# A streaming-encoder layer: sums of squares folded in fp32 ahead of the ones-matmul, and the mixer as one stream beside the second feed-forward

**Profiler page.** One profiled execution on the slowest core, in us unless ns is written; L12 is line 12 of the kernel. 1 busy time (PEld: TensorE's weight loads), 2 busy tenths in 40 slices (PEclk: granted clock), 3 DMA queues, 4 the chain that ended last, 5 costly groups with the idle time before them and its releaser, 6 DMA issues.

```text
span 5321.2 us, 85284 instructions; the slowest of 8 cores (5283.1 to 5321.2 us)
## 1 busy us (share of the span) xinstructions
PE 4887.9 (92%) x30680; PEld 2642.7 (50%) x30680; DVE 1957.9 (37%) x3798; ACT 2092.4 (39%) x3301; POOL 341.3 (6%) x353
## 2 busy tenths in 40 slices
PE   5599999999999999699997889999999999999998
PEld 2244644444444444455554655555555555555553
DVE  1123342332223222444442544344444434434442
ACT  1112222222222222564543554544555455455541
POOL 1010000000000000110000010100101000010000
PEclk9799999999999999799998999999999999999999
DMA  9845334151111114244556645445455444544544
GB/s 149 123 76 76 74 72 80 54 109 47 40 40 40 48 48 132 67 123 136 152 120 147 169 127 142 123 131 154 114 145 145 123 132 142 153 116 141 148 117 127
DMA packets 397531, 585.59 MB, mean 110 GB/s; under 512 B 64576, under 2 KB 247616, under 8 KB 384320
## 3 DMA queue, kind: packets, MB, share of 16 engines
q1 hardware_dynamic: 373104, 519.05, 34.3%
q0 software_dynamic: 24016, 61.09, 9.0%
HBM read 546.55 MB, written 118.12 MB: 125 GB/s over the span
## 4 chain that ended last, share of the span: by engine, by line
PE 79%; DMA 8%; ACT 4%; DVE 4%; issue 3%; SPq 1%; another core or an unknown queue 1%; POOL 0%; DVEq 0%; ACTq 0%; POOLq 0%
PE ps L722 76%; PE ps L1080 2%; DMA hm<-sqA 2%; DVE X L1203 2%; ACT L508 1%; DMA rgu<-wguB 1%; DMA stk<-cu 1%; DMA cu<-U 1%; DMA slab<-wad 1%; DMA rdn<-wddB 1%; DMA V5T<-v5d 1%; SPq L1073 1%; DVE hT L704 1%; DVE hT L708 1%
## 5 line engine op out<-in xcount | busy, mean ns | idle before, releaser
L722 PE MATMUL ps<-hT,rgu 128*128 128x512 bf16 (+2 forms) x5984 | 1382.6, 385 | 174.8 <-DVE hT L708 74.8
L722 PE MATMUL ps<-hT,Wgu 128*128 128x512 bf16 (+2 forms) x5984 | 1280.2, 373 | 60.4 <-DVE aT L850 39.6
L722 PEld LDWEIGHTS ps<-hT,rgu 128*128 128x128 bf16 x5984 | 596.6, 101 | 822.7 <-issue 294.6
L722 PEld LDWEIGHTS ps<-hT,Wgu 128*128 128x128 bf16 x5984 | 584.8, 99 | 707.0 <-issue 80.7
L722 PE MATMUL ps<-aT,rdn 128*128 128x512 bf16 (+2 forms) x2992 | 649.4, 370 | 9.4 <-DMA rdn<-wddB 9.1
L722 PE MATMUL ps<-aT,Wd 128*128 128x512 bf16 (+2 forms) x2992 | 640.1, 371 | 7.1 <-DMA Wd<-wdd 7.1
L850 DVE TENSOR_TENSOR aT<-ps,sgA 128x512 bf16<-128x512 f32 (+2 forms) x374 | 249.5, 667 | 938.3 <-PE ps L722 731.8
L849 ACT ACTIVATE sgA<-ps 128x512 bf16<-128x512 f32 (+2 forms) x374 | 216.0, 578 | 859.3 <-PE ps L722 711.8
L508 ACT ACT_TABLE_LOAD x366 | 469.6, 1283 | 144.2 <-PE ps L722 63.4
L722 PE MATMUL ps<-hTm,Win 128*128 128x256 bf16 (+1 forms) x4224 | 505.5, 271 | 1.2 <-DVE U L1049 0.7
L1190 DVE TENSOR_TENSOR aT<-ps,sg 128x512 bf16<-128x512 f32 (+2 forms) x374 | 249.0, 666 | 663.1 <-PE ps L722 605.5
(11 more groups left out here) (108 smaller groups left out, 3179.9 us busy)
## 6 DMA issues: line engine op xcount, KB each, us to landing
rgu<-wguB SPq DMA_DIRECT2D x748, 256.0 KB, 3.4
rdn<-wddB SPq DMA_DIRECT2D x272, 352.0 KB, 3.1
stk<-cu SPq DMA_DIRECT2D x496, 71.0 KB, 3.4
X<-x SPq DMA_DIRECT2D x32, 1024.0 KB, 9.1
XA<-xd SPq DMA_DIRECT2D x15, 2048.0 KB, 9.1
x<-XA SPq DMA_DIRECT2D x30, 1024.0 KB, 4.0
yd<-X SPq DMA_DIRECT2D x30, 1024.0 KB, 3.9
hTm<-hm SPq DMA_DIRECT2D x32, 512.0 KB, 4.4
```

The costliest lines, as they stand in the source:

```text
L722: x = e.matmul(o, lhsT=l, rhs=r, start=start and i == 0, stop=stop and i == len(pairs) - 1)
```

**Timings so far.**

| what | before |
|---|---|
| time, median of 3 runs | 5325.4 us (5307.48 to 5806.46) |
| profiled execution: its own time, span | 5322.78 us, 5321.2 us |
| spans of the 8 cores | 5283.1 to 5321.2 us |
| busy PE, PEld | 4887.9 us (92%), 2642.7 us (50%) |
| busy DVE, ACT, POOL | 1957.9 us (37%), 2092.4 us (39%), 341.3 us (6%) |
| mean granted TensorE clock of the profiled core | 0.960 of full speed |
| chain that ended last: PE, DMA, ACT, DVE, issue | 79%, 8%, 4%, 4%, 3% |
| the matmul helper's line (L722) in that chain | 76% |

**Reference program.**

```python
x = x + 0.5 * gt1 * swiglu(modulate(x, ffn1_g, sh1, sc1), ffn1_wg, ffn1_wu, ffn1_wd)
z_lx, z_lg, z_cv, z_cg = split(modulate(x, mix_g, sh2, sc2) @ w_in)
lru_out = rg_lru(causal_dwconv4(z_lx), ...) * gelu(z_lg)
v = silu(layer_norm(causal_dwconv31(z_cv * sigmoid(z_cg)), cm_ln_g, cm_ln_b))
merged = concat(rms_norm(lru_out, out_g_lru), rms_norm(v, out_g_conv)) @ w_out
x = x + gt2 * merged
x = x + 0.5 * gt3 * swiglu(modulate(x, ffn2_g, sh3, sc3), ffn2_wg, ffn2_wu, ffn2_wd)
y = rms_norm(x, final_g)
# rg_lru: a = exp(log_a); b = sqrt(1 - a*a) * (i * y); h = a * h + b
```

**Change tried.** The squares are written in fp32 and added on VectorE before one product with the ones. Where the sum runs over 1024 channels (`sumsq`, and the end of the mixer tile) the fp32 sum is split into two bf16 parts, and both are multiplied; inside the mixer (`fold`, `foldsq`, and the norm of the recurrent group) one bf16 sum is multiplied. Four exponentials per mixer tile become one Square. The mixer tiles become one generator that runs ahead along a curve of targets; hp2 is issued per mixer tile, while the down product of the feed-forward tile before is issued. The second feed-forward takes its outputs from four PSUM banks instead of three; its last norm shares bank 6 with the norms of the mixer.

```diff
-    def sumsq(x, k, n, bank, sq):
-        q = sq[k % len(sq)]
+    def sumsq(x, k, n, bank, acc, tmp, hi, lo):
+        q = tmp[k % len(tmp)] if k else acc
         S.add('act', lambda e: e.activation(out=q[:, 0:n], in_=x, func=AF.Square))
-        mmg(PS[bank][:, 0:n], [(ones[:], q[:, 0:n])], k == 0, k == 7)
+        if k:
+            S.add('dve', lambda e: e.tensor_tensor(out=acc[:, 0:n], in0=acc[:, 0:n], in1=q[:, 0:n], op=ALU.add))
+        if k == 7:
+            twosum(acc[:, 0:n], hi[:, 0:n], lo[:, 0:n], lambda: bank[:, 0:n])
+
+    def twosum(acc, hi, lo, out):
+        S.add('dve', lambda e: e.tensor_copy(out=hi, in_=acc))
+        S.add('dve', lambda e: e.tensor_tensor(out=lo, in0=acc, in1=hi, op=ALU.subtract))
+        mmg(out, [(ones[:], hi), (ones[:], lo)])
...
+    hb = [S.sb("hb%d" % i, [128, MN], BF16, UOFF + 512 * i) for i in range(2)]
...
-        return PS[nf[0] % 3]
+        return PS[(0, 1, 2, 7)[nf[0] % 4]]
...
+        def fold(q, out):
+            S.add('dve', lambda e: e.tensor_tensor(out=fb[:, :, 0:nt], in0=q[:, 0:2, 0:nt], in1=q[:, 2:4, 0:nt], op=ALU.add))
+            S.add('dve', lambda e: e.tensor_tensor(out=out[:, 0:nt], in0=fb[:, 0, 0:nt], in1=fb[:, 1, 0:nt], op=ALU.add))
+
+        def foldsq(V, out):
+            for z, T in ((0, fa), (2, fb)):
+                S.add('act', lambda e, z=z, T=T: e.activation(out=T[:, :, 0:nt], in_=V[:, z:z + 2, 0:nt], func=AF.Square))
+            S.add('dve', lambda e: e.tensor_tensor(out=fa[:, :, 0:nt], in0=fa[:, :, 0:nt], in1=fb[:, :, 0:nt], op=ALU.add))
+            S.add('dve', lambda e: e.tensor_tensor(out=out[:, 0:nt], in0=fa[:, 0, 0:nt], in1=fa[:, 1, 0:nt], op=ALU.add))
...
-        for c in range(4):
-            S.add('act', lambda e, c=c: e.activation(out=TI[:, c, 0:nt], in_=TR[:, c, 0:nt], func=AF.Exp,
-                                                     scale=der[:, c, 2:3], bias=der[:, c, 2:3]), bat=bt)
...
+        S.add('act', lambda e: e.activation(out=TI[:, :, 0:nt], in_=TR[:, :, 0:nt], func=AF.Square), bat=bt)
...
-        mmg(lambda: z1[:, 0:nt], [(ones[:], YL[:, c, 0:nt]) for c in range(4)])
+        S.add('dve', lambda e: e.tensor_tensor(out=TR[:, 0:2, 0:nt], in0=TR[:, 0:2, 0:nt], in1=TR[:, 2:4, 0:nt], op=ALU.add))
+        S.add('dve', lambda e: e.tensor_tensor(out=YL[:, 0, 0:nt], in0=TR[:, 0, 0:nt], in1=TR[:, 1, 0:nt], op=ALU.add))
+        mmg(lambda: z1[:, 0:nt], [(ones[:], YL[:, 0, 0:nt])])
...
-        S.add('dve', lambda e: e.tensor_copy(out=vb[:, :, 0:nt], in_=V[:, :, 0:nt]))
-        S.add('act', lambda e: e.activation(out=vq[:, :, 0:nt], in_=V[:, :, 0:nt], func=AF.Square))
         z2 = Bank('s')
-        mmg(lambda: z2[:, 0:nt], [(ones[:], vb[:, c, 0:nt]) for c in range(4)])
-        mmg(lambda: z2[:, 256:256 + nt], [(ones[:], vq[:, c, 0:nt]) for c in range(4)])
+        fold(V, hb[0])
+        foldsq(V, hb[1])
+        mmg(lambda: z2[:, 0:nt], [(ones[:], hb[0][:, 0:nt])])
+        mmg(lambda: z2[:, 256:256 + nt], [(ones[:], hb[1][:, 0:nt])])
...
-            mmg(lambda: z4[:, 0:nt], [(ones[:], q2[:, 0, :]), (ones[:], q2[:, 1, :])], h == 0, h == 3)
+            q = fb if h else fa
+            S.add('act', lambda e, h=h, q=q: e.activation(out=q[:, :, 0:nt], in_=X[:, 2 * h:2 * h + 2, off:off + nt], func=AF.Square))
+            if h:
+                S.add('dve', lambda e: e.tensor_tensor(out=fa[:, :, 0:nt], in0=fa[:, :, 0:nt], in1=fb[:, :, 0:nt], op=ALU.add))
+        S.add('dve', lambda e: e.tensor_tensor(out=rsX[:, off:off + nt], in0=fa[:, 0, 0:nt], in1=fa[:, 1, 0:nt], op=ALU.add))
+        twosum(rsX[:, off:off + nt], hb[0][:, 0:nt], hb[1][:, 0:nt], lambda: z4[:, 0:nt])
...
-            sumsq(X[:, m, 0:nt], m, nt, 7, sq2)
-        rstd(rsY[:, 0:nt], PS[7][:, 0:nt], D)
+            sumsq(X[:, m, 0:nt], m, nt, zz, rsY, tq2, sq2[0], sq2[1])
+        rstd(rsY[:, 0:nt], lambda: zz[:, 0:nt], D)
...
-        merge(ffn2(t), [mixer(i) for i in mixes[t + 1]] if t + 1 < NF else [], 0.9)
-        if t + 1 < NF:
-            merge(hp2(t + 1), [], 1.0)
+    knots = []
+    x = -X0[0] * 0.25
+    m = 0
+    for t in range(NF):
+        knots.append((x, m + len(mixes[t])))
+        m += len(mixes[t])
+        x = sum(X0[:t]) + X0[t] * (2 + KNOT) / 3
...
+    def follow(ops, xa, xb):
+        for i, o in enumerate(ops):
+            x = xa + (xb - xa) * i / len(ops)
+            while mdone[0] < len(mx) and mpos() < target(x):
+                mstep()
+            while not S.fits_banks(o):
+                mstep()
+            S.put(o)
...
+        follow(r, xa, xm)
+        n = len(r2)
+        for i, o in enumerate(r2):
+            while pend:
+                for h in pend.pop(0):
+                    S.put(h)
+            follow([o], xm + (xb - xm) * i / n, xb)
```

More of the change, by code:

```diff
@@ L736, in build_program @@
     rs1 = LA("rsA", [128, NT], F32)
+    tq1 = [S.sb("tqA", [128, NT], F32, W0 + LA.off - 2048 - 3072)]
+    tq0 = [S.sb("tqB%d" % i, [128, NT], F32, W0 + ACT0 + 8192 + i * 2048) for i in range(4)]
     slab1 = [LA("slab%d" % i, [128, 4, 128], BF16) for i in range(2)]
@@ L757, in stats1 @@
         for k in range(8):
-            sumsq(XA[t % 2][:, k, 0:n], k, n, 6, sq1)
+            sumsq(XA[t % 2][:, k, 0:n], k, n, PS[6], rs1, tq0 if t == 0 else tq1, sq1[2], sq1[1])
         rstd(rs1[:, 0:n], PS[6][:, 0:n], D)
@@ L860, in build_program @@
             resid(X[:, m], p, 0, m, segs_of(c0, nt))
-            sumsq(X[:, m, 0:nt], m, nt, 7, sq1)
+            sumsq(X[:, m, 0:nt], m, nt, PS[7], rs1, tq1, sq1[2], sq1[1])
             if m % 4 == 3:
@@ L882, in build_program @@
     U = LB("U", [128, 4, MN], BF16)
+    UOFF = W0 + LB.off - 2048
     tC = LB("tC", [128, 2, MN], F32)
+    fb = LB("fb", [128, 2, MN], F32)
     stk = [LB("stk%d" % i, [128, 4, MN + 28], BF16) for i in range(2)]
@@ L886, in build_program @@
     assert LB.off <= 90112, LB.off
-    vb = LB("vb", [128, 4, MN], BF16)
-    vq = LB("vq", [128, 4, MN], BF16)
+    fa = LB("fa", [128, 2, MN], F32)
+    hb = [S.sb("hb%d" % i, [128, MN], BF16, UOFF + 512 * i) for i in range(2)]
     RS = [LB("RS%d" % i, [128, MN], F32) for i in range(3)]
@@ L901, in build_program @@
     sq2 = [LB("sq2_%d" % i, [128, NT], BF16) for i in range(2)]
+    tq2 = [S.sb("tq2", [128, NT], F32, W0 + LB.off - 2048)]
     rsX = LB("rsX", [128, NT], F32)
@@ L1031, in mixer @@
         S.add('pool', lambda e: e.tensor_tensor(out=GL[:, :, 0:nt], in0=TI[:, :, 0:nt], in1=GL[:, :, 0:nt], op=ALU.mult))
-        S.add('act', lambda e: e.activation(out=YL[:, :, 0:nt], in_=GL[:, :, 0:nt], func=AF.Square))
+        S.add('act', lambda e: e.activation(out=TR[:, :, 0:nt], in_=GL[:, :, 0:nt], func=AF.Square))
         z1 = Bank('s')
-        mmg(lambda: z1[:, 0:nt], [(ones[:], YL[:, c, 0:nt]) for c in range(4)])
+        S.add('dve', lambda e: e.tensor_tensor(out=TR[:, 0:2, 0:nt], in0=TR[:, 0:2, 0:nt], in1=TR[:, 2:4, 0:nt], op=ALU.add))
+        S.add('dve', lambda e: e.tensor_tensor(out=YL[:, 0, 0:nt], in0=TR[:, 0, 0:nt], in1=TR[:, 1, 0:nt], op=ALU.add))
+        mmg(lambda: z1[:, 0:nt], [(ones[:], YL[:, 0, 0:nt])])
         rstd(RS[0][:, 0:nt], lambda: z1[:, 0:nt], DL)
@@ L1103, in mixer @@
             S.add('act', lambda e, c=c: e.activation(out=V[:, c, 0:nt], in_=V[:, c, 0:nt], func=AF.Silu, scale=vs(c, 40), bias=vs(c, 41)))
-        S.add('act', lambda e: e.activation(out=vq[:, :, 0:nt], in_=V[:, :, 0:nt], func=AF.Square))
         z3 = Bank('s')
-        mmg(lambda: z3[:, 0:nt], [(ones[:], vq[:, c, 0:nt]) for c in range(4)])
+        foldsq(V, hb[0])
+        mmg(lambda: z3[:, 0:nt], [(ones[:], hb[0][:, 0:nt])])
         rstd(RS[1][:, 0:nt], lambda: z3[:, 0:nt], DL)
@@ L1123, in mixer @@
                 resid(X[:, m, off:off + nt], lambda p=p, m=m: p[:, 256 * (m % 2):256 * (m % 2) + nt], 1, m, segs)
-            q = sq2[h % 2]
-            q2 = q[:].rearrange("p (c n) -> p c n", c=2)[:, :, 0:nt]
-            S.add('act', lambda e, h=h, q2=q2: e.activation(out=q2, in_=X[:, 2 * h:2 * h + 2, off:off + nt], func=AF.Square))
-            mmg(lambda: z4[:, 0:nt], [(ones[:], q2[:, 0, :]), (ones[:], q2[:, 1, :])], h == 0, h == 3)
+            q = fb if h else fa
[4 more added lines that the diff above has]
+        twosum(rsX[:, off:off + nt], hb[0][:, 0:nt], hb[1][:, 0:nt], lambda: z4[:, 0:nt])
         rstd(rsX[:, off:off + nt], lambda: z4[:, 0:nt], D)
@@ L1130, in mixer, with mixed, hp2 @@
         return P, L, C, E
[L1132 to L1164, removed]
+    fdone = [0]
+    def mixed(p, t):
+        P, L, C, E = p
+        for x in P:
+            yield x
+        il = ic = 0
+        while il < len(L) or ic < len(C):
+            l = ic == len(C) or (il < len(L) and il * len(C) <= ic * len(L))
+            if not S.fits_banks(L[il] if l else C[ic]):
+                l = not l
+            if l:
+                il += 1
+                yield L[il - 1]
+            else:
+                ic += 1
+                yield C[ic - 1]
+        assert fdone[0] >= t - 1, (t, fdone)
+        for x in E:
+            yield x
```

(62 more changed lines are left out.)

**Predicted.** The prediction took TensorE to bound the kernel before and after the change. From 5325 us it took off 119 us for fewer ones products and 75 us for the order, clock included, giving 5130 us, range 5040 to 5230.

**Outcome.** Faster: a run takes 3.2% less time than it did.

| | before | after |
|---|---|---|
| time, median (range, runs) | 5561.79 us (5307.48 to 5806.46, 4) | 5143.82 us (5136.81 to 5156.46, 4) |
| ratio to before, 95% interval | | 0.9678 (0.9634 to 0.9722) |
| profiled execution: its own time, span | 5322.78 us, 5321.2 us | 5139.94 us, 5138.3 us |
| busy PE, DVE, ACT | 4887.9, 1957.9, 2092.4 us | 4712.4, 2490.6, 2221.4 us |
| table loads of ScalarE, 1.283 us each | 366 | 494 |

The account below looks back on a forecast made before the run.

Parts of the forecast that it names:

- 119 us of ones products, nearly all on the path: Whole kernel, TensorE: fewer products with the ones, 40 us and 20 us in the feed-forwards, 59 us in the mixer.
- off the path: Second part, VectorE: some 20 us added per tile of about 170 us, 42% busy becomes 54%, without delaying the kernel.
- Of 117 us of waits at the boundary and at the banks 75 come back, because hT is made during the down product: Second feed-forward, TensorE: waits of 64.3 us for hT and 52.4 us for sg; early hT and fourth bank return 75 us.
- The way to slower: Second part: TensorE stops at 149 ones products for the ScalarE-VectorE chain, 460 us, about 5670 us; slower by over 2%: 0.07.
- the first term: Whole kernel: fewer ones-matmuls on TensorE save 119 us, nearly all on the path.

**Why the total was right and its terms were not.**

**The main cause.** The kernel became 3.2% faster because the mixer now runs as one stream ahead of the second feed-forward, with the next tile's input (hp2) made per mixer tile, and that feed-forward has a fourth bank. With these two and only the last norm folded (which is what frees the bank) the kernel already took 0.9717 of before; the whole change takes 0.9678. Neither does it alone: the order by itself measured 0.9917, the bank with all sums folded but in the old order 0.9898. Starting from the folded sums (0.9955), the order takes off 1.1%, the bank 0.6%, and both 2.8%. That the two give 1.1% more together than one by one is only just outside what the four intervals allow; the waits below bear it out.

**Why they need each other.** In the old order the normalised input hT of a feed-forward tile was complete 12.5 us after the end of the down product of the tile before (the steady tiles), and TensorE waited for it at each tile boundary, 74.8 us in all; with the sums folded it was 17.3 us and 136.9 us. With the stream of mixer tiles hT is complete 23 to 36 us before that end in the steady tiles of every run with it, and the wait vanishes. But with three banks TensorE then runs into the banks: with the order alone the wait for the Silu that frees one grew from 57.1 to 130.8 us, and with all sums folded and three banks it was 95.8 us, beside 59.2 us for the folded sums. The fourth bank brought these two to 48.5 and 2.5 us, though another bank wait, for the product on VectorE that reads the second bank (aT), rose from 8.3 to 30.8 us. In the old order the fourth bank cut the wait for the Silu from 44.3 to 16.8 us, but left 139.7 us at the boundary, and the wait for streamed weights rose from 17.4 to 40.0 us. With both, the granted clock of the second part rises from 0.96 to 0.98. The Trainium skill, in "TensorE: Matmul & The Clock Gate", section "A second HAM failure mode: psum-queue depth-cycling", describes TensorE idling briefly between groups as it cycles through PSUM banks, and the clock moving between its two levels, 1.2 and 2.4 GHz, for that reason. The trace agrees in direction: with three banks instead of four, everything else alike, the wait for the Silu that frees a bank was 95.8 instead of 48.5 us and the granted clock of the second part 0.97 instead of 0.98.

**"119 us of ones products, nearly all on the path": the step that failed.** The prediction counted the products with the ones that the folded sums save, and took nearly all of their time off the kernel's. The size of the work was right. In the first part a steady tile's pitch, read from the first products of two tiles, fell from 117.4 us (1521.3 to 1638.7 us) to 114.8 us (1523.5 to 1638.3 us), and with the products put back in the first part and in the mixer TensorE was busy 49 us more in the first part and 54 us more in the second. But for these 103 us of work the kernel took 0.9717 instead of 0.9678 of before, some 20 us, and the intervals overlap: it can be nothing, and at most some 50 us. Folding all the sums was worth as little elsewhere: the kernel took 0.9955 of before in the old order, and with the new order and three banks 0.9844 instead of 0.9917, some 25 and 40 us.

What came in place of the saved work was waiting. In the old order TensorE worked 108 us less in the second part, but waited 62 us more for hT. In the new order with four banks it idled 162 us with the mixer's sums folded and 118 us with the products put back: its wait for the Silu that frees a bank was 48.5 instead of 20.3 us, the one for the mixer's merged output (MT) 15.3 instead of 3.3 us, and those for streamed weights 28.3 instead of 16.2 us; only the wait for the mixer's squares fell, from 16.6 to 2.5 us. ScalarE was busy 1630 instead of 1559 us and VectorE 1599 instead of 1433 us in that part. VectorE's share came out as forecast, 55% for 54%, but "off the path" did not follow from it: the first part shows VectorE holding TensorE up, below. That the longer lists of ScalarE and VectorE also make the longer waits of the second part is argued from the traces; a TensorE that simply arrives earlier would meet some of them too, and no run parts the two.

**Where the first part gave its 47 us back.** After the change it begins its products 5 us later and loses 16 us in its third tile (its pitch there is 136.9 instead of 121.2 us) and 10 us between its last product and the first of the second feed-forward (129 instead of 119 us), on top of smaller stops. The third tile can be read in the timeline after (start, length, instruction, idle time before it). VectorE:

```profile
455.66 0.75 DVE L704 SCALAR_TENSOR_TENSOR sqA<-XA,AB_A,rsA 128x512 bf16<-128x512 f32 x1 [9.13 <-DMA hm<-sqA]
...
467.63 0.75 DVE L704 SCALAR_TENSOR_TENSOR sqA<-XA,AB_A,rsA 128x512 bf16<-128x512 f32 x1 [10.17 <-DMA hm<-sqA]
...
474.61 0.68 DVE L862 TENSOR_TENSOR aT<-ps,sgA 128x512 bf16<-128x512 f32 x1
```

and TensorE:

```profile
475.44 27.19 PE L722 MATMUL ps<-hT,Wgu 128*128 128x512 bf16 x112 [14.22 <-DVE aT L862]
```

VectorE stands still until a store of the mixer's input has landed and its staging buffer is free; the product for aT is behind it in VectorE's list, and TensorE waits 14.22 us for the bank. Before, VectorE waited 5.4 us for these stores between 380 and 560 us, after, 26.1 us. The loss comes with the folded sums: with the products put back the third tile took 119.4 us, VectorE waited 5.4 us for these stores, and the step to the second feed-forward took 115 us; with the folded sums in the old order the tile took 135.3 us and the step 131 us. Which of the added operations brings VectorE and the stores together like this was not isolated.

**"Of 117 us of waits at the boundary and at the banks 75 come back, because hT is made during the down product": too small.** Order, fourth bank and folded last norm together gave 2.8%, some 150 us, where the prediction had 75 us and, for the products of the last norm, 20 us. The reason fits what the traces show at the boundary: hT is complete 29 us before the down product ends instead of 12.5 us after it, and the wait for it is gone. Whether hp2 had to be issued early for that, or the stream alone does it, stays open: a run with hp2 recorded behind the down product took 0.9667 of before, but the program that orders the instructions still placed it within the down product, 25 us before its end. At the banks the reason fits less: the waits there are not smaller than before (48.5 and 30.8 us against 57.1 us), because the stream brings new ones that the fourth bank only takes back. What the prediction sized too small goes beyond the waits: between before and the kernel with the products put back, the second part differs by 98 us of idle time and by 74 us of busy TensorE time, of which only 102 products of 0.2 us, some 20 us, are saved work; its granted clock was 0.96 before and 0.99 there.

**The way to slower** (TensorE stopping at every folded product, 460 us) did not come about. It showed in small with three banks, as a wait of 59.2 us for the folded sums in the second part; with four banks it is 2.5 us.

That the predicted 5130 us stands so near 5143.82 us is therefore luck, two errors that partly cancel: of the first term, the 99 us for the products put back in that run were some 80 us too much, and the 95 us for the order, the bank and the last norm were some 55 us too little. What stays open: the fourth bank was not tried without the folded last norm, which it needs, the stream of mixer tiles was not set apart from hp2 per mixer tile, and the Square in place of four exponentials not from the sums.

**What to carry to other kernels.**

Work taken off the busiest engine is worth its time only if what replaces it does not make that engine wait in its fixed order; an engine that is busy 55% of the time can still be late. When an order removes one wait, look for the resource that the engine meets next (here PSUM banks) and change both, or each looks small by itself. When a program orders the instructions, read in the trace that an edit of the order has moved them, before its time is read as an answer. And a change of sums can pay most by the bank it frees, not by the products it saves.

**What the runs showed of the hardware that was not expected.**

Taking idle time away gave back more than the idle time: from before to the kernel with the products put back, idle time in the second part fell by 98 us, busy time by 74 us, of which only some 20 us are products saved, and the granted clock rose from 0.96 to 0.99. Both the order and the sums came with more table loads of 1.283 us on ScalarE: 366 before, 447 with the order alone, 451 with the folded sums alone, 494 with both and the fourth bank, and 433 with the products put back.
